# A mixture-of-experts layer on one core: earlier reads of expert rows, a new task order, fused norms and moved products

## What was changed

Four things are changed. The last solo task is moved ahead, so that the last two tasks are pairs, which hold the four lowest ranks; so the first four rows of a token in `y_rows` are never written by them. The three loads that hold those first four rows (0, 2 and 4) are issued behind the last weight load, when the scatters of the tasks up to the third last have landed, and only loads 1, 3 and 5 wait for the last scatter; the buffers of the loads are dealt out anew, and TensorE takes the sums in the order 0, 2, 1, 3, 4, 5. The norm (both times) multiplies by the gain while ScalarE takes the root and folds the scale and the bias into one operation, where there were three; in the first norm each half waits for its own half of the products. The first gate and up products of the shared expert and the two small products that number the tokens go ahead of the third tile's turns, with the VectorE operations that use the latter between the second and the third tile's norms.

```diff
 R_TOK, R_CHOSEN, R_GATES, R_PERM, R_PICKED, R_IDS, R_ROWS, R_MOST = range(1, 9)
-M_SCORE, M_COUNT, M_PERM, M_POS = range(1, 5)
+M_TOK, M_SCORE, M_COUNT, M_PERM, M_POS = range(1, 6)
 PREP_ZRAW, PREP_XT, PREP_FR, PREP_F, PREP_S, PREP_Z = 1, 2, 4, 6, 6, 14
...
         out.append(pair)
-        while solos and (N_SOLO - N_FIX - len(solos) + 1) * len(pairs) <= (i + 1) * (N_SOLO - N_FIX):
+        while solos and (N_SOLO - N_FIX - len(solos) + 1) * (len(pairs) - 2) <= (i + 1) * (N_SOLO - N_FIX):
             out.append(solos.pop(0))
...
 N_USE = (NE + 1) // N_SLOT
-YIN = [(f"r_wd{j}", 16 * N_USE + 16) for j in range(5)] + [("r_gu0", 32 * N_USE + 16)]
+YIN = [(f"r_wd{j}", 16 * N_USE + 16) for j in range(4)] + [("r_gu0", 32 * N_USE + 16), ("r_wd4", 16 * N_USE + 16)]
+N_LEFT = 2 * N_SOLO + 3 * (NE - N_SOLO)
+assert N_TASK % 2 == 0 and len(TASKS[-1]) + len(TASKS[-2]) == 4
 USE_OF = [[(n + 1) // N_SLOT for n in range(NE) if TASK_OF[n] == j] for j in range(N_TASK)]
...
         y_in = [flat(t, 4096, off).rearrange("p (j n) -> p j n", j=4)
-                for t, off in ((ring, 4096), (ring, 8192), (inv, 0), (hx, 0), (qr, 0), (qr, 4096))]
+                for t, off in ((ring, 4096), (hx, 0), (inv, 0), (qr, 0), (ring, 8192), (qr, 4096))]
...
-        S_BANK = [6, 7, 5]
+        S_BANK = [7, 4, 5]
         S_DOWN = [(2, 3), (7, 4), (5, 4)]
...
+            y_v = y_rows.rearrange("(t p j) d -> t p j d", p=P, j=N_ACT)
+
+            def y_load(j):
+                load(y_in[j], y_v[j // 2][:, 4 * (j % 2):4 * (j % 2) + 4, :], YIN[j][0])
+
+            for k in range(2):
+                sp_.wait_ge(S(f"r_sc{k}"), 16 * (N_TASK // 2 - 1))
+            sp_.wait_ge(S("r_gu_mm"), N_TASK - 1)
+            y_load(0)
+            y_load(4)
+            sp_.wait_ge(S("r_dn_mm"), N_TASK - 1)
+            y_load(2)
+
             sp_.wait_ge(S("route"), R_MOST)
...
                 left_tasks(sp_, left)
+                sp_.wait_ge(S("l_done"), N_LEFT + 1)
+                for j in (0, 2, 4):
+                    sp_.wait_ge(S(YIN[j][0]), YIN[j][1])
+                    y_load(j)
             sp_.wait_ge(S("routed"), 1)
-            y_v = y_rows.rearrange("(t p j) d -> t p j d", p=P, j=N_ACT)
-            for j in range(2 * TILES):
-                load(y_in[j], y_v[j // 2][:, 4 * (j % 2):4 * (j % 2) + 4, :], YIN[j][0])
+            for j in (1, 3, 5):
+                y_load(j)
             for t in range(TILES):
...
                     src = src_banks[j]
+                    if which == 0:
+                        dve.wait_ge(S("wo_mm"), 2 * t + j + 1)
                     if rest is not None:
...
                 st.do(V.bn_aggr(stat[:, 1, 0:2], stat[:, 0, 0:12]))
-                inv_root(stat[:, 1, 1:2], 1.0, LN_EPS, 7 + 3 * which + t)
-                ts(xs[:, t, :], xs[:, t, :], stat[:, 1, 0:1], stat[:, 1, 1:2], ALU.subtract, ALU.mult)
-                rows = (ln1_rows, ln2_rows)[which]
-                tt(xs[:, t, :], xs[:, t, :], rows[:, 0, :], ALU.mult)
-                tt(xs[:, t, :], xs[:, t, :], rows[:, 1, :], ALU.add, name)
+                rows, var = (ln1_rows, ln2_rows)[which], stat[:, 1, 1:2]
+                ts(var, var, 1.0, LN_EPS, ALU.mult, ALU.add, "var_in")
+                stt(xs[:, t, :], xs[:, t, :], stat[:, 1, 0:1], rows[:, 0, :], ALU.subtract, ALU.mult)
+                dve.wait_ge(S("var_root"), 7 + 3 * which + t)
+                st.do(V.reciprocal(var, var))
+                stt(xs[:, t, :], xs[:, t, :], var, rows[:, 1, :], ALU.mult, ALU.add, name)
...
             for t in range(TILES):
-                dve.wait_ge(S("wo_mm"), 2 * t + 2)
                 layernorm(t, [bank[[4, 5, 6, 7, 0, 1][2 * t + j]][:, :] for j in range(2)], 0, "x1")
                 if t:
-                    modulate(6, 24, 32, [2, 3, 4, 5, 6, 7], [t - 1])
-            modulate(6, 24, 32, [2, 3, 4, 5, 6, 7], [2])
+                    modulate(6, 24, 32, [2, 3, 4, 5, 2, 3], [t - 1])
+                if t == 1:
+                    dve.wait_ge(S("route_mm"), M_TOK)
+                    cp(count_up, bank[7][:, P:2 * P])
+                    for i in range(TILES):
+                        ts(tok_id[:, i, 0:1], bank[7][:, 0:1], float(P * i - NOWHERE), None, ALU.add)
+                        ts(tok_id[:, i, 1:2], bank[7][:, 0:1], float(N_ACT), float(N_ACT * P * i - 1 - NOWHERE),
+                           ALU.mult, ALU.add, "route" if i == TILES - 1 else None)
+            modulate(6, 24, 32, [2, 3, 4, 5, 2, 3], [2])
...
             dve.wait_ge(S("pool_chain"), n_route[0])
-            cp(count_up, bank[7][:, P:2 * P])
-            for t in range(TILES):
-                ts(tok_id[:, t, 0:1], bank[7][:, 0:1], float(P * t - NOWHERE), None, ALU.add)
-                ts(tok_id[:, t, 1:2], bank[7][:, 0:1], float(N_ACT), float(N_ACT * P * t - 1 - NOWHERE),
-                   ALU.mult, ALU.add, "route" if t == TILES - 1 else None)
-
             dve.wait_ge(S("scores"), 1)
...
                 tt(rest, rest, y_in[j][:, 3, :], ALU.add)
-                dve.wait_ge(S("ys_mm"), j + 1)
+                dve.wait_ge(S("ys_mm"), [3, 4, 6][t])
                 layernorm(t, [bank[2 * t][:, :], bank[2 * t + 1][:, :]], 1, "y_ready", rest)
...
                     pe.wait_ge(S("x1"), t)
-                    turn_x([2, 3, 4, 5, 6, 7], "x_turned", [t - 1], True)
-            pe.wait_ge(S("x1"), 3)
-            turn_x([2, 3, 4, 5, 6, 7], "x_turned", [2], True)
-            pe.wait_ge(S("hT"), 12)
-            for t in range(3):
-                for k in range(KC):
-                    last = mm(bank[6][:, NE * t:NE * t + NE], hT[:, k, tok(t)], rw_sb[:, k, :],
-                              start=(k == 0), stop=(k == KC - 1))
-
-            mm(bank[7][:, 0:1], masks[:, 0, 0, :], ones[:, 0:1], start=True, stop=True)
-            last = mm(bank[7][:, P:2 * P], ones[:, :], masks[:, 0, 0, :], start=True, stop=True)
-            sig(last, "route_mm")
-
-            for i in range(6):
-                for k in range(4):
-                    last = tr(bank[i][:, tok(k)], hT[:, 4 * (i % 2) + k, tok(i // 2)], ident[:, :])
-                sig(last, "x_turned")
-
+                    turn_x([2, 3, 4, 5, 2, 3], "x_turned", [t - 1], True)
...
                     sig(last, "sgu_mm")
+
+            mm(bank[7][:, 0:1], masks[:, 0, 0, :], ones[:, 0:1], start=True, stop=True)
+            sig(mm(bank[7][:, P:2 * P], ones[:, :], masks[:, 0, 0, :], start=True, stop=True), "route_mm")
+            pe.wait_ge(S("hT"), 8)
+            pe.wait_ge(S("r_gu0"), 32)
+            pe.wait_ge(S("route"), R_TOK)
+            s_gate_up(0)
+            pe.wait_ge(S("x1"), 3)
+            turn_x([2, 3, 4, 5, 2, 3], "x_turned", [2], True)
+            pe.wait_ge(S("hT"), 12)
+            for t in range(3):
+                for k in range(KC):
+                    last = mm(bank[6][:, NE * t:NE * t + NE], hT[:, k, tok(t)], rw_sb[:, k, :],
+                              start=(k == 0), stop=(k == KC - 1))
+
+            sig(last, "route_mm")
+
+            for i in range(6):
+                for k in range(4):
+                    last = tr(bank[i][:, tok(k)], hT[:, 4 * (i % 2) + k, tok(i // 2)], ident[:, :])
+                sig(last, "x_turned")
+
...
-            pe.wait_ge(S("r_gu0"), 32)
             pe.wait_ge(S("scores"), 1)
-            s_gate_up(0)
             pe.wait_ge(S("h2_tok"), 6)
...
                 left_tasks(pe, left)
-
-            pe.wait_ge(S("routed"), 1)
+                for j in (0, 2, 4):
+                    pe.wait_ge(S(YIN[j][0]), YIN[j][1] + 16)
+
             pe.wait_ge(S("y_sh"), 6)
-            for j in range(2 * TILES):
+            for j in (0, 2, 1, 3, 4, 5):
+                if j == 4:
+                    pe.wait_ge(S("r_oA"), N_TASK)
+                    pe.wait_ge(S("r_oD"), N_TASK)
                 t, rows = j // 2, range(4 - 2 * (j % 2))
...
                 for i in range(2):
```

## The program it belongs to

```python
mix = merged.astype(x.dtype) @ p['w_o']
x = LN(DN_ALPHA * x + (1 + ga1) * mix)
h2 = x * (1 + sc2) + sh2
x = LN(DN_ALPHA * x + (1 + ga2) * MoE(h2))

def MoE(h):
    scores = sigmoid(h @ router_w)
    # bias added, best 4 of 8 groups kept, top 8 experts of what is left
    gates = ROUTED_SCALE * scores[top8] / sum(scores[top8])
    y = sum over the 8 experts e of a token:
            gates[e] * (silu(h @ we_gate[e]) * (h @ we_up[e])) @ we_down[e]
    return y + (silu(h @ ws_gate) * (h @ ws_up)) @ ws_down
```

## Baseline

| what | value |
|---|---|
| median of three runs | 1385.89 us |
| the profiled execution's own time | 1384.96 us |
| its span in the trace | 1383.2 us |
| TensorE matmul busy | 1211.7 us (88% of the span) |
| VectorE busy | 480.7 us (35%) |
| ScalarE busy | 231.8 us (17%) |
| GpSimd busy | 128.7 us (9%) |
| DMA over the span | 319.31 MB, mean 231 GB/s |
| DMA in the 40 slices of 34.6 us, slices 24 to 37 | 389 426 423 421 408 408 411 420 397 407 409 401 408 254 GB/s |
| reads of `y_rows` first issued | 1324.39 us |
| last VectorE operation of the second norm begins | 1378.85 us |

### Its profile

How to read it: one execution, slowest core, us unless ns; L and a number is a source line. 1 busy time by engine, 2 the same in 40 slices (tenths; PEclk the granted TensorE clock), 3 DMA queues, 4 the chain that set the end, 5 groups by cost and what they waited for, 6 DMA issues and landing times. The chain is left out here.

```text
span 1383.2 us, 18468 instructions
## 1 busy us (share of the span) xinstructions
PE 1211.7 (88%) x7580; PEld 685.7 (50%) x7580; DVE 480.7 (35%) x1130; ACT 231.8 (17%) x450; POOL 128.7 (9%) x175
## 2 busy tenths in 40 slices
PE   5899999987899999989879999889888888878956
PEld 2455646566787687644465543434333433334322
DVE  1522268664464364411652221211111111112118
ACT  1221343322202202201021111111111111111100
POOL 6000001013100000000001111111111111111000
PEclk9998799988799999999969999989999999999988
DMA  9665611200421110234074689999999999999673
GB/s 331 221 224 200 237 61 31 61 8 3 144 72 32 61 33 1 105 143 184 0 319 180 260 315 389 426 423 421 408 408 411 420 397 407 409 401 408 254 297 128
DMA packets 94099, 319.31 MB, mean 231 GB/s; under 512 B 20694, under 2 KB 35626, under 8 KB 68284
## 3 DMA queue, kind: packets, MB, share of 16 engines
q1 hardware_dynamic: 80104, 290.10, 53.6%
q0 software_dynamic: 10944, 25.19, 4.7%
q10 hardware_dynamic: 2964, 2.80, 0.7%
HBM read 305.85 MB, written 26.87 MB: 241 GB/s over the span
## 5 line engine op out<-in xcount | busy, mean ns | idle before, releaser
L2235 PE MATMUL bank<-ring,MT 128*64 128x512 f32 (+1 forms) x608 | 211.6, 684 | 53.7 <-issue 53.7
L1661 PE MATMUL bank<-hx,ring 128*128 128x384 f32 x416 | 148.8, 521 | 2.8 <-ACT hx L732 2.2
L2235 PEld LDWEIGHTS bank<-ring,MT 128*64 128x64 f32 (+1 forms) x608 | 69.9, 164 | 157.8 <-issue 157.8
L1521 DVE SCALAR_TENSOR_TENSOR gate<-zs,slot_gate,bank 128x256 f32<-128x256 f32 x38 | 18.3, 480 | 330.8 <-ACT zs L996 330.8
L1661 PEld LDWEIGHTS bank<-hx,ring 128*128 128x128 f32 x416 | 84.4, 205 | 64.4 <-issue 16.1
L2235 PE MATMUL bank<-qr,MT 128*64 128x512 f32 (+1 forms) x208 | 96.2, 617 | 4.2 <-issue 4.2
L2235 PE MATMUL bank<-hx,MT 128*64 128x512 f32 (+1 forms) x208 | 93.3, 602 | 5.2 <-issue 5.2
L2220 PE MATMUL bank<-inv,qr 128*64 128x512 f32 (+1 forms) x304 | 94.4, 595 | 0.0
L1806 PE MATMUL bank<-hx,ring 128*128 128x384 f32 x256 | 89.0, 507 | 1.2 <-DMA ring<-in_w_in_dram 1.2
L501 POOL DMA_INDIRECT MT<-h_rows,slot_ids x38 | 38.8, 1020 | 463.0 <-PE bank L2145 443.3
L2220 PE MATMUL bank<-qr 128*64 128x512 f32 (+1 forms) x208 | 76.3, 595 | 0.6 <-ACT qr L1000 0.6
(11 more groups left out here) (413 smaller groups left out, 1672.9 us busy)
## 6 DMA issues: line engine op xcount, KB each, us to landing
ring<-in_we_gate_dram SPq DMA_DIRECT2D x38, 1024.0 KB, 14.6
ring<-in_we_up_dram SPq DMA_DIRECT2D x38, 1024.0 KB, 24.4
inv<-in_we_down_dram SPq DMA_DIRECT2D x38, 1024.0 KB, 22.4
qr<-in_we_down_dram SPq DMA_DIRECT2D x26, 1024.0 KB, 20.0
ring<-in_w_ada_dram SPq DMA_DIRECT2D x12, 2048.0 KB, 14.4
ring<-in_w_in_dram SPq DMA_DIRECT2D x7, 2048.0 KB, 8.6
qr<-in_we_gate_dram SPq DMA_DIRECT2D x13, 1024.0 KB, 14.7
qr<-in_we_up_dram SPq DMA_DIRECT2D x13, 1024.0 KB, 26.3
```

Source lines behind the costliest of these rows:

```text
L1521: V.scalar_tensor_tensor(out=act_t[:, j % 2, :], in0=sil[:, j % 2, :], scalar=slot_gate[:, j % 6:j % 6 + 1], in1=gu_bank(j)[:, DE:2 * DE], ...
L1661: last = mm(bank[4 + n % 4][:, 0:T], ring[:, u, k, tok(c)], hT[:, k, :], start=(k == 0), stop=(k == KC - 1))
L2235: last = mm(two(gu_bank(j)[rows, :]), hgT[:, j % 2, k, rows], gu_w[slot][:, :, k, :], start=(k == 0), stop=(k == KC - 1))
```

## Forecast, written ahead of the run

The prediction took a serial path after the last down product, finally paced by VectorE's norms, as the bound there: 1385.9 - 16 - 3 - 2.5 = 1364.4, made 1366 us by contention of early reads with the last scatters; range 1358 to 1374.

## Measured

The kernel now needs 0.67% less time.

The changed kernel took 1380.07 us (median of 20 runs, 1375.09 to 1386.23) where the kernel before took 1388.9 (20 runs): a ratio of 0.9933, 95% interval 0.9919 to 0.9946. It is faster by 7.5 to 11 us, and not by the 20 us that were forecast. The execution traced took 1380.52 us, with a span of 1378.7.

The account below looks back on a forecast made before the run.

Parts of the forecast that it names:

- behind the last down product: From the last down product to the kernel's end: a one-after-another path of 64.8 us would become 49, 16 us less.
- an earlier last product: End of the expert stage: with pairs last, TensorE ends nearer to the last weights, so the last down product comes 3 us earlier.
- the routing: Choice of experts: shared products of 7 us no longer hold TensorE to 722.7 with the choice ready at 719.4; net gain 2.5 us.
- The step that failed: Final path: three of six y_rows reads and 17 us of TensorE's sums (two first halves at 8.6) move into the last two tasks.
- the late reads: After the last down product: about 6 us until these reads start, 7 for the first, 3.4 for a sum of two rows.
- the held-up scatter: Strongest slower case: late pair weights, and early reads delaying the last scatter; stage ends 18 us later, kernel 1388 us; slower: 0.03.
- the norms: Kernel's end, VectorE setting the pace: three norms of 8.9 us each, from 10.1, with two adds of 1.2 between them.
- The store: Last step of the kernel, after the final norm: 3 us.
- The 0.56 us: Last solo task in the kernel before: read as TensorE hardly waiting for weights, while the DMA had slackened to 254 GB/s.
- The third norm: First norm stage: VectorE waits for TensorE's turns, ending at 687.2, so this ends some 2 us later, 697 for 695.

## Afterwards

### Why the prediction was right in its direction and wrong in its size

The change was forecast to save 20 us, 16 of them behind the last down product, 3 by an earlier last product and 2.5 by the routing. It saved about 9 (1388.9 to 1380.07 us). Of the 14 us between the forecast of 1366 and the measured time, 3 are the time of the kernel before, which three runs gave as 1385.89 us and twenty as 1388.9, and 10 are the part behind the last down product.

**The main cause: the sums of the early reads stayed behind the last down product, and the early reads disturb what they run beside.** The step that failed is the one that took three reads and 17 us of TensorE's sums out of the path, into the last two tasks, and left all other terms as they were. The part behind the last down product was to fall from 64.8 to 49 us; it fell to 59.2. The first norm was to begin 16.4 us after that product (6 to the late reads, 7 for the first, 3.4 for its sum); it began 26.4 us after it. TensorE set that time, with 3.8 us of wait, 19.1 us for the early sums (the first four rows of each token in tiles 0 and 1, from reads 0 and 2) and 3.4 us for the first late sum.

About half of these 10 us lies in the plan itself. Nothing could be summed inside the last tasks: read 0, the first of the early reads, landed at 1318.2 us, 1.3 us ahead of the end of the last down product, and the program has all sums behind that product. So the early sums could only fill the wait for the late reads, which the forecast had at 13 us, and they need 17.2 at the upper clock (four pieces of 0.86 and 3.43 us). With these and the wait of 0.76 us that TensorE had in the kernel with one early read, the first norm would begin 21.4 us after the last product; this is an estimate from the traces, and no kernel with the sums in another place was run.

The other half is the disturbance. The first sum began 3.8 us behind the last product and not 0.76, and on a clock that had fallen (a granted clock of 0.77 and 0.81 in the two stretches of 4 us from 1322 on, pieces of 5.03 and then 3.43 us), so that the early sums took 19.1 us. The late reads were late as well: they were to leave 6 us after the last product and left after 11.3, since the last scatter landed in 8.5 us while the early reads filled the DMA engines, and it lands in 2.7 where they don't. Alone, with 7.4 us for the read and 3.4 for its sum, that would have put the first norm 22.1 us after the product, so TensorE's own path was the longer one. With two of the three early reads put back behind the last scatter (and the sums in the order of the reads) the kernel took 1375.31 us and not 1380.56, the scatter landed in 2.7 us, the first sum began after 0.76 us, and the first norm 16.5 us after the last product. With all three put back it took 1384.88. So three early reads are worth 4.3 us, and one alone 9.6.

The forecast had named the held-up scatter, as the strongest way to the other side, and allowed under 2 us for it in the sum. A scatter's landing under load could have been read in the trace of before: among weight loads it took 9 to 11 us there (five scatters from 1228 to 1290 us), and 3.2 at the end, where the DMA was free.

What the 3.8 us are before the first sum is argued, not shown. Read 0 had landed (12.0 us after its issue at 1306.23, and the last product ended at 1319.48), and the profile names no releaser. TensorE jumps there over a block that this data never enters, and a load of 16 KB of instructions, which ends at 1321.7, stands among the DMA of that stretch; with one early read such a load is over before 1318.5, ahead of the last product's end at 1319.18. In both kernels the first sum begins 1.5 us after the end of that load. That it waits behind the reads fits both; a kernel without the block was not tried.

**Right: the norms.** Forecast 8.9 us each and 29 us for three with the adds between; measured 9.1 and 29.7 (1345.91 to 1375.63). The store took the 3 us forecast, and a late read alone 7.4 for 7.

**Wrong: the last product 3 us earlier by the new order.** With the order alone undone (reads late in both) the times were 1384.01 and 1384.88 us, the same. The 0.56 us that the forecast reads as a wait for the last weights is a wait of the solo's down products for ScalarE. In the trace of the kernel before, the solo's first products began at 1303.12 us, 0.4 us after the last of their weights had landed (issued at 1271.09, 31.6 us to landing), so there was little to come nearer to. With the reads late, the last gate and up weights land at 1301.4 us with the new order and at 1303.0 with the old, and the last product ends 17.6 and 17.1 us after them. In the changed kernel the last pair waits 6.27 us for these weights, and its first products then run at the lower clock level (granted 0.52 from 1300 to 1305), so that they take 9.74 us where an undisturbed pair takes 7.1.

**Half right: the routing.** The third norm was to end 2 us later, and the first weights do leave 2.0 us later after the w_o products (54.8 us for 52.8). The forecast's own times (the shared products ended at 722.7 us, the choice was ready at 719.4, and 2 us go off for the norm) give 1.3 us and not the net 2.5, and more came: the count of the chosen experts no longer waits behind the shared products, and the first task starts 3 to 7 us sooner (112.3 to 113.4 us after the w_o products, for 116.8 and 119.3). But the expert stage then takes 562 to 563 us for 559 to 560, at the same 400 GB/s or so of weights: an earlier start is half paid back in the expert stage, whose weights leave 2.0 us later; that the weights set its end is argued from this. The times give more than the traces here. Norms and products together took 1384.01 us against 1391.24, and norms alone 1385.91 against 1391.31, where the forecast gave 2.5 us to the routing and 1.2 to one norm. By the traces, the last product ends 676.8 us after the w_o products with norms and products, against 676.1 and 679.4 in two executions of the kernel before, and 1.3 us are the last norm's. Some 3 us of the difference of the medians (7.2) are thus seen in no stage, even against the longer of the two, and as the kernel before gave medians of 1389.4 and 1391.3 in two sets of runs taken together, part of it is spread between runs. That remains open; it does not touch the main cause.

### What to carry to other kernels

Work moved under the end of a stage can start only when its data has landed and where it stands in its engine's program: here neither let 17 us of sums begin before the last product. It also shares the stage's queues: price the wait that it lengthens (here a small scatter, 2.7 us alone and 8.5 beside reads of 2 MB each) before counting what it takes off the path. The first of several early reads can be worth more alone than all together: move what the next engine can use at once, and leave the rest behind the transfer that everybody waits for. And an engine that is brought nearer to its last data waits for it cold: 6 us of wait cost 2.6 us more in its first products.

### What was not expected of the hardware

The last scatter was late long after the DMA was free again: from 1326 to 1330 us the mean share of the 16 engines was 0.04, at 16 GB/s, and the scatter still had not landed. It is small (its tile has 512 KB, of which 0.24 MB move where it runs alone). The DMA view of the changed kernel from 1326 to 1328 us, in 40 slices of 0.05 us (below: queue, kind, packets, MB, share; q0 is the scatter's queue, q1 that of the reads):

```profile
GB/s 0 0 0 0 0 0 0 0 0 0 82 0 0 328 0 0 0 0 0 0 0 0 0 0 0 82 0 0 328 0 0 0 0 0 0 0 0 0 0 0
...
q1 hardware_dynamic: 2, 0.03, 3.8%
q0 software_dynamic: 2, 0.01, 1.0%
```

A packet of 4 KB of the scatter (82 GB/s in its slice) and one of 16 KB of a read (328) follow each other by turns, and the next 4 KB come 0.6 us after the 16. A share of 0.04 is less than one engine of 16, so the end of such a transfer hangs on a few late pieces and not on the bandwidth. Why these pieces were so far behind the others, no run here shows.

The Trainium skill, "DMA: Bandwidth & Descriptors", section "Queues, rings and completion order", says that each DMA engine takes turns between the queues that it has work for, a whole packet at a time. The traces agree: the last packets of the two queues alternate, and the scatter, on a queue of its own, landed in 8.5 us beside the reads and in 2.7 without them.

The same DMA engines also bring instructions, on a queue of their own (q8 in the changed kernel): one load of 16 KB lies in the stretch in which TensorE waited 3.79 us at a jump. Nothing in the forecast had a term for it.
